# A hybrid decoder layer on eight cores: x is loaded with features on partitions, the second stage's staging and gate weights get no queue waits, and seven feed-forward weight units are loaded during attention

## The chip, the cores and the metric

One Trainium2 chip, all 8 cores, one launch. The time is the device time in microseconds of the slowest core. No core talks to another: core c computes block c of 128 tokens out of 1024, and gets tokens 0 to 128(c + 1) with zeros in front, so that every core runs the same program on 1024 rows.

## The reference

x is (1, 1024, 1024), one layer (DEPTH 1), all f32. Cut to what matters:

```python
mod = c @ w_mod + b_mod; sh1, sc1, g1, sh2, sc2, g2 = split(mod, 6)
h = rms_norm(x, norm_mix) * (1 + sc1) + sh1
u_conv, u_q, u_kv, u_gate, u_lx, u_lg = split(h @ w_in, ...)
y_conv = conformer_conv(u_conv)      # GLU, causal conv of 31 taps, LayerNorm, silu, @ conv_w_out
y_nsa = nsa_mixer(u_q, u_kv, u_gate) # compressed, selected and windowed attention, @ nsa_w_out
y_lru = rglru_block(u_lx, u_lg)      # conv of 4 taps, gates, scan, * gelu(u_lg), @ lru_w_out
gm = sigmoid(h @ w_merge + b_merge)
merged = gm_conv * y_conv + gm_nsa * y_nsa + gm_lru * y_lru
x = x + g1 * (merged @ w_out)
h2 = rms_norm(x, norm_ffn) * (1 + sc2) + sh2
a, b = split(h2 @ w_ffn_in, 2)       # 2816 wide each
x = x + g2 * ((silu(a) * b) @ w_ffn_out)
return rms_norm(x, final_norm)
```

With 1024 keys there are 16 blocks of 64 and 16 are selected, so the selected branch is causal attention over all keys.

## The kernel before, in words

**Numbers.** Products that need more than one pass of precision are made of halves: ScalarE copies a weight unit to an fp32r high half (`make_hi`, line 343), VectorE subtracts it from the raw unit, in place, for the low half (`make_low`, line 349), and TensorE makes three products (high x high, low x high, high x low). Other products are plain f32.

**Weights.** All weights but a few come in units of 128 x 1024 f32 (0.524 MB), in the order of the list `UNITS`. The SyncE queue (SP) alone loads them (`load_unit`, line 445), strictly in its program's order, into `RAWU` (9 slots) and, from the feed-forward part on, `RAWX` (4 more). `slots()` works out in advance which slot a unit gets and whose use it waits for. High halves live in `HIU` (6 slots, of which 4 are lent to other tiles from `ks` on) and `HIX` (4).

**Stage 1.** x comes as 8 tiles of 128 tokens (`load_x`, line 431), between the tiles of `mod0` (line 440, the rows of w_mod for sh1 and sc1) and the broadcast row c (`CROW`). For a tile ScalarE sums the squares (line 560), VectorE and ScalarE make the root (lines 1311, 1312, 564), VectorE scales the rows (line 1316), TensorE turns eight blocks (line 884), and both copy them to `XT`. VectorE makes the scale and shift columns by a dot of a `mod0` row with c (`mod0_cols`, line 1329). From `XT` come the plain h (`HPL`, line 1353), its high half `HH` (ScalarE, line 581) and its low half `HL` (VectorE, line 1361), in halves of 512 tokens, and TensorE makes the lx products (line 892, 192 matmuls) as the halves appear.

**Stage 2.** TensorE's order: kc, vc, ks, vs, kw, vw (`chan`, line 935; the first four 48 matmuls of 512 columns each, the windowed two of 320), and between them the gates of the recurrent block (`lru_gate(a, c)`, line 958) with weights `WAX`, of which two of four channels fit; `compress_in(0)` and `(1)` (line 970), the small `compress_out`, the turning of the values to `V`, and the conv inputs (line 993). `compress_in` reads `ST2`, which VectorE stages from PSUM (`stage`, line 1493, eight copies of 64 partitions); the half that must change partitions goes to `ST` first and from there by two DMAs of ScalarE's queue (`cross`, line 672). SP loads `WAX` 2 and 3 when the order of loads comes to them (after `w1v1` and `g1`; line 451). The recurrent block's VectorE part is `lru_conv` and `lru_scan`, its ScalarE part `lru_r`, `lru_i`, `lru_a` (two passes, the second an Exp) and `lru_root` (a Sqrt, line 665). The attention masks are finished on VectorE in `masks()`, after `own_h()`. Then come the lg and q products (line 1066) and, on VectorE, the taps of the conv.

**Attention.** Eight steps (head by head): scores (line 1106), maxima on VectorE (line 1628), exponents on ScalarE, turning (line 1115) and values (line 1127) on TensorE; every step carries one filling job, a merge gate's products (line 1066) or an output projection, whose result VectorE takes (`used`, line 1679), and some rows of the remaining modulation (`mod_row`, line 1329), which SP loads into three buffers `MP` (`load_mod_row`, line 459). SP's order inside a step is: first mod rows, two units, the other mod rows, the other units, and after steps 1 and 3 the broadcast row `b_merge` (line 468). The end of a step's VectorE work in step 4 is `small_used`, for which TensorE waits ahead of the scores of step 6.

**The rest.** The attention output's projection, gates and merge, `wo` (line 1066), the norm, then 11 rounds of the feed-forward part: 4 units `fi` (line 1049, 24 matmuls) and 2 units `fo` (line 1281, 12). The first four `fi` units have `RAWX` slots and wait for the attention output's projection (`out_nsa11`); SP loads them after `wo`.

## Time and profile before

| | us |
|---|---|
| median of 3 runs (500.89 to 503.64) | 502.96 |
| the profiled execution's own time | 504.53 |
| its span on the slowest core, number 2 | 502.8 |
| spans of the eight cores | 500.3, 488.4, 502.8, 491.9, 490.0, 492.9, 492.5, 499.8 |
| PE busy on core 2 | 445.7 |
| DVE, ACT, POOL busy on core 2 | 348.3, 220.3, 6.5 |

Engines: PE is TensorE's matmul side, DVE VectorE, ACT ScalarE, POOL GpSimd, SP SyncE with most of the DMA queues. The lines of the profile name the line of the kernel, the engine, the operation and the tiles. PEclk is the TensorE clock that was granted, as a share of full speed. In the chain of waits every piece is what the end of the execution was waiting for at that time; "issue" is time in which the engine waited for nothing that the profile shows. Busy time of another engine than the one in the chain costs nothing by itself.

### The profile page before, as it was taken

Reading aid. Unit: us, or ns where it says so; the run is one execution under the profiler, and the core shown is the slowest. Engines: PE = TensorE matmul, PEld = TensorE weight load, DVE = VectorE, ACT = ScalarE, POOL = GpSimd, SP = SyncE. Lnnn points to the kernel's source line nnn. Section 1 sums busy time; section 2 is a strip of 40 time slices with the busy share of each in tenths; the row PEclk is TensorE's granted clock in tenths of the full one; section 3 lists DMA queues with packets and bytes.
Section 4 is the critical chain, followed back from the end, with each engine's and each line's share of the span. In section 5 each row is a group of like instructions: output and inputs, shape, how many; then the busy total and the mean of one; then the engine's idle time right before and its main releaser. Section 6 shows DMA issues by size and latency. Waiting matters only on the chain.

```text
span 502.8 us, 5498 instructions; the slowest of 8 cores (488.4 to 502.8 us)
## 1 busy us (share of the span) xinstructions
PE 445.7 (89%) x1931; PEld 333.0 (66%) x1931; DVE 348.3 (69%) x647; ACT 220.3 (44%) x332; POOL 6.5 (1%) x24
## 2 busy tenths in 40 slices
PE   0466999999997399999999997999996999999994
PEld 0445888877796298655767665676443788888873
DVE  4689995564498805969976857384434789788755
ACT  3266352202463535334324331344143977577562
POOL 5000000000000000000000000000000000000000
PEclk9978989999998788889899997899997788888898
DMA  8996730418413916998379899747598599999921
GB/s 264 332 324 220 217 102 19 149 43 166 126 49 113 193 42 175 339 319 263 90 201 277 312 232 300 289 135 269 167 306 309 158 326 323 329 332 325 350 116 42
DMA packets 34571, 108.65 MB, mean 216 GB/s; under 512 B 7536, under 2 KB 8432, under 8 KB 34544
## 3 DMA queue, kind: packets, MB, share of 16 engines
q1 hardware_dynamic: 30384, 107.28, 66.9%
q10 hardware_dynamic: 4160, 1.03, 1.9%
q8 instruction: 15, 0.25, 0.2%
q14 instruction: 12, 0.10, 0.1%
HBM read 106.74 MB, written 0.52 MB: 213 GB/s over the span
## 4 chain that ended last, share of the span: by engine, by line
PE 80%; DMA 7%; DVE 7%; issue 2%; ACT 2%; SPq 0%; DVEq 0%; ACTq 0%
PE PS L1066 19%; PE PS L1049 14%; PE PS L935 10%; PE PS L892 10%; PE PS L1281 6%; PE PS L1127 4%; PE PS L993 4%; PE PS L1106 3%; DMA X<-x 3%; PE PS L958 3%; PE PS L1115 2%; DMA ST<-ST 2%; DMA WM<-mod 1%; DVE CACC L1520 1%; PE PS L970 1%
## 5 line engine op out<-in xcount | busy, mean ns | idle before, releaser
L1066 PE MATMUL PS<-RAWU,OWNH 128*128 128x512 f32 x128 | 65.4, 646 | 0.6 <-DVE GM L1679 0.6
L765 ACT ACTIVATE PT<-PS 128x512 f32<-128x512 f32 (+1 forms) x32 | 16.6, 542 | 72.8 <-PE PS L1115 72.8
L349 DVE TENSOR_TENSOR LOU<-RAWU,HIU 128x1024 fp32r<-128x1024 f32 x37 | 44.0, 1219 | 3.1 <-ACT HIU L343 3.0
L1329 DVE CUSTOM_DVE_ANT_0 MP<-MP,CROW,COLS 128x1024 f32<-128x1024 f32 x24 | 30.4, 1281 | 17.1 <-DMA MP<-mod_rest 16.9
L1066 PEld LDWEIGHTS PS<-RAWU,OWNH 128*128 128x128 f32 x128 | 24.3, 206 | 22.1 <-issue 21.1
L343 ACT ACTIVATE HIU<-RAWU 128x1024 fp32r<-128x1024 f32 x37 | 37.3, 1050 | 2.0 <-DMA RAWU<-units 2.0
L884 PE MATMUL PS<-IDENT,X 128*128 128x128 f32 x64 | 12.6, 369 | 23.9 <-DVE X L1316 23.9
L1520 DVE SCALAR_TENSOR_TENSOR CACC<-CVI,COLS,CACC 128x128 f32<-128x128 f32 x120 | 32.3, 344 | 0.0
L1127 PEld LDWEIGHTS PS<-V,PT 128*128 128x128 f32 x208 | 26.5, 192 | 8.8 <-issue 7.7
L892 PE MATMUL PS<-HH,HIU 128*128 128x512 f32 x64 | 27.6, 431 | 3.9 <-DVE HL L1361 3.8
L884 PEld LDWEIGHTS PS<-IDENT,X 128*128 128x128 f32 x64 | 10.7, 193 | 25.4 <-issue 12.9
L892 PE MATMUL PS<-HH,LOU 128*128 128x512 f32 x64 | 27.1, 424 | 0.0
L892 PE MATMUL PS<-HL,HIU 128*128 128x512 f32 x64 | 27.0, 421 | 0.0
L1127 PE MATMUL PS<-V,PT 128*128 128x64 f32 x208 | 26.2, 269 | 0.6 <-ACT PT L765 0.6
L1049 PE MATMUL PS<-HIU,H2H 128*128 128x512 f32 x52 | 22.8, 439 | 1.0 <-issue 1.0
L349 DVE TENSOR_TENSOR LOX<-RAWX,HIU 128x1024 fp32r<-128x1024 f32 x15 | 18.0, 1221 | 8.1 <-ACT HIU L343 8.1
L1049 PE MATMUL PS<-LOU,H2H 128*128 128x512 f32 x56 | 23.3, 416 | 0.0
L935 PE MATMUL PS<-HH,HIU 128*128 128x512 f32 (+1 forms) x96 | 23.2, 383 | 0.0
L1049 PE MATMUL PS<-HIU,H2L 128*128 128x512 f32 x52 | 22.7, 437 | 0.0
L349 DVE TENSOR_TENSOR LOU<-RAWU,HIX 128x1024 fp32r<-128x1024 f32 x18 | 21.2, 1218 | 1.6 <-ACT HIX L343 1.6
L1329 DVE CUSTOM_DVE_ANT_0 WM<-WM,CROW,COLS 128x1024 f32<-128x1024 f32 x16 | 20.1, 1276 | 1.6 <-DMA WM<-mod 1.6
L935 PE MATMUL PS<-HH,LOU 128*128 128x512 f32 (+1 forms) x96 | 21.2, 363 | 0.0
(255 smaller groups left out, 957.4 us busy)
## 6 DMA issues: line engine op xcount, KB each, us to landing
RAWU<-units SPq DMA_DIRECT2D x119, 512.0 KB, 6.5
MP<-mod_rest SPq DMA_DIRECT2D x24, 512.0 KB, 7.1
RAWX<-units SPq DMA_DIRECT2D x21, 512.0 KB, 6.0
WM<-mod SPq DMA_DIRECT2D x16, 512.0 KB, 11.1
X<-x SPq DMA_DIRECT2D x8, 512.0 KB, 13.7
RAWU<-mod_rest SPq DMA_DIRECT2D x8, 512.0 KB, 5.8
BM<-b_merge SPq DMA_DIRECT2D x3, 512.0 KB, 6.6
ST<-ST ACTq DMA_DIRECT2D x4, 252.0 KB, 8.4
```

What stands on the lines that cost most here:

```text
L343: act.activation(high_half(name), raw(name), ACT.Copy).then_inc(s["w_hi"], 1)
L349: dve.tensor_tensor(low_half(name), raw(name), high_half(name).bitcast(F32), ALU.subtract).then_inc(s["w_lo"], 1)
L884: last = pe.transpose(out, X[:, i, k * P:(k + 1) * P], IDENT[:])
L892: ins = pe.matmul(PS[:, c + 4 * half, :], w[:, k % 2, c * P:(c + 1) * P], h[:, k, positions(half)], start=(k == 0 and n == 0), stop=(k == ...
L935: last = pe.matmul(out, w[:, k, :], h[:, k, a:a + n], start=(i == 0), stop=(i == 3 * KT - 1))
L993: last = pe.matmul(PS[:, bank + h, 0:NCV], w[:, k, :], OWNH[:, k, :], start=(k == 0), stop=(k == KT - 1))
L1049: last = pe.matmul(out, h[:, k, :], w[:, i, cols], start=(n == 0), stop=(n == len(terms) - 1))
L1066: last = pe.matmul(out, h[:, k, :], w[:, i, :], start=(k == 0), stop=(k == nk - 1))
L1127: last = pe.matmul(PS[:, 6, br * HD:(br + 1) * HD], PT[0:m, (NG * u + k) % 2, n - 4 * k, :], v, start=(n == 0 or TILES[n - 1][0] != br), s ...
L1281: last = pe.matmul(PS[:, 6 + h, :], y[:, i % 2, f, :], w[:, 0, h * HW:(h + 1) * HW], start=(i == 0 and f == 0 and n == 0), stop=(i == NF - ...
L1329: return dve.tensor_tensor_reduce(w, w, CROW[:], 1.0, bias, ALU.mult, ALU.add, out)
L1520: ins = dve.scalar_tensor_tensor(CACC[:, c, :], src, w, CACC[:, c, :], ALU.mult, ALU.add)
```

## The change

It has three parts. (1) x is loaded turned (features on partitions) straight into `XT`; squares are taken by feature tile on ScalarE and added up over the eight tiles on VectorE; TensorE sums over the partitions with a column of ones, and spreads the reciprocal roots over all partitions as `RSB`; h is `(XT * GSC0) * RSB + GSH0` in tiles of 1024 tokens. c comes as one row of 4 KB and is spread by TensorE. x is loaded ahead of all but one `mod0` tile. `masks()` moves to the start, among the additions. (2) The staging for `compress_in` writes `ST2` directly, half on VectorE (4 copies) and half on ScalarE (4 copies), with no DMA; `WAX` has buffers for all four channels; `lru_root(c)` moves right behind `lru_a(c)` in ScalarE's order, and some copies of that order behind them; `vw` has a high half slot of its own; `stage(1)` comes after `lru_scan(1)`. (3) RAW slots for the feed-forward part are 9 + 7, placed where high halves, `RI1` and `LXT` were, high half slots 2 + 7; the first seven units (`fi00` to `fi12`) are loaded at the end of attention steps 0 to 6.

```diff
-NRLX, NHIX = 4, 4
+RAW_LATE_KB = (100, 104, 108, 112, 128, 132, 136)
+HI_LATE_KB = (176, 180, 184, 188, 140, 50.5, 54.5)
+NRLX, NHIX = len(RAW_LATE_KB), len(HI_LATE_KB)
...
-HI_SLOT, HI_BEFORE, _ = slots(SPLIT, NHI, NHIX, False, (2, 3, 4, 5))
+HI_SLOT, HI_BEFORE, _ = slots(SPLIT, NHI, NHIX, False, (4, 5))
...
+            elif u >= AT["fi00"] and table is RAW_BEFORE:
+                eng.wait_ge(*unit_used("vw"))
+                eng.wait_ge(s["lru_done"], CC)
             elif u >= AT["fi00"]:
                 eng.wait_ge(*unit_used("out_nsa11"))
...
+            load_x(0)
+            sp.dma_start(C1[:], c_d.unsqueeze(0)).then_inc(s["c_loaded"], 16)
+            for k in range(1, KT):
+                load_x(k)
+                if k == 5:
+                    load_mod0(0, (0,))
+            load_mod0(0, (1, 2, 3))
+            load_unit("lx0")
+            for b in range(1, 4):
                 load_mod0(b)
                 load_unit(f"lx{b}")
...
-                if UNITS[u] in ("w1v1", "g1"):
-                    load_wax(2 + (UNITS[u] == "g1"))
+                if UNITS[u] == "w1k0":
+                    sp.wait_ge(*unit_used("lx3"))
+                    for i in range(2):
+                        sp.wait_ge(wax_loaded[i], 16)
+                    load_wax(2)
+                    load_wax(3)
...
                 if u in (1, 3):
                     load_b_merge((u + 1) // 2)
+                if u < NRLX:
+                    load_unit(UNITS[AT["fi00"] + u])
...
+            def square(k):
+                act.wait_ge(x_loaded[X_SEM[k]], 16 * X_SEM.count(X_SEM[k]))
+                act.activation(SQ[:, k, :], XT[:, k, :], ACT.Square).then_inc(s["x_sq"], 1)
+            def h_high(k):
+                act.wait_ge(s["h_scaled"], k + 1)
+                act.activation(HH[:, k, :], HPL[:, k, :], ACT.Identity, bias=GSH0[:, k:k + 1]).then_inc(s["h_hi"], 1)
...
+            def stage_act(a):
+                act.wait_ge(*unit_used("w1k1" if a else "kc"))
+                src = flat[HD:P, 2 * HW * a:2 * HW * a + S].rearrange("p (c l o) -> p o l c", o=2, l=NL // 2)
+                for o in range(2):
+                    dst = ST2[o * HD:(o + 1) * HD, :, NCMP:2 * NCMP]
+                    for h in range(2):
+                        act.activation(dst[:, h * NL // 2:(h + 1) * NL // 2, :], src[:, o, :, h:h + NCMP], ACT.Copy).then_inc(s["st_out_act"], 1)
...
             hi("vs")
+            stage_act(0)
             lru_r(0)
             lru_i(0)
             lru_a(0)
-            cross(0)
+            lru_root(0)
             put(KALL[:, 0:S], 4, S, unit_used("ks"), "ks_out")
             lru_r(1)
             hi("kw")
-            lru_root(0)
             put(VST[:], 4, S, unit_used("vs"), "vs_out")
+            hi("vw")
             lru_i(1)
-            hi("vw")
             lru_a(1)
+            lru_root(1)
             hidden(0)
+            stage_act(1)
             put_window(KALL[:, S:], unit_used("kw"), "kw_out")
             lru_r(2)
-            lru_root(1)
             put_window(VWT[:], unit_used("vw"), "vw_out")
             lru_i(2)
+            lru_a(2)
...
             act.activation(V[:, 0:NB, :], PS[:, 4:6, :], ACT.Copy).then_inc(s["vt_out"], 1)
-            lru_a(2)
-            cross(1)
+            lru_root(2)
...
+            pe.wait_ge(s["sq_added"], KT - 1)
+            for j in range(NB):
+                last = pe.matmul(PS[:, 6, j:j + 1], SQ[:, 0, j * P:(j + 1) * P], ONES[:, 0:1], start=True, stop=True)
...
+            for j in range(NB):
+                last = pe.matmul(PS[:, 2 + j // 4, (j % 4) * P:(j % 4 + 1) * P], RSTD[:, j:j + 1].to_broadcast([P, P]), IDENT[:], start=True, stop=True)
...
+            for k in range(KT):
                 wait_unit(pe, f"lx{k // 2}")
+                pe.wait_ge(s["h_lo"], k + 1)
+                for half in range(2):
+                    for c in range(CC - half):
+                        ins = lx_products(c, k, half)
...
+            for k in range(1, 4):
+                add_squares(k)
+            masks()
+            for k in range(4, KT):
+                add_squares(k)
+            mod0_cols(0, 0, 2)
+            dve.wait_ge(s["ss_mm"], 1)
+            link(dve.tensor_scalar(RTMP, PS[:, 6, 0:NB], 1.0 / D, EPS, ALU.mult, ALU.add))
+            dve.reciprocal(RTMP, RTMP).then_inc(s["x_recip"], 1)
+            mod0_cols(0, 2, 4)
+            mod0_finish(0)
...
+            h_scale(0)
+            low("lx0")
+            h_low(0)
+            h_scale(1)
             mod0_cols(1, 0, 1)
+            h_low(1)
+            mod0_cols(1, 1, 4)
+            for b in range(1, 4):
                 mod0_finish(b)
+                h_scale(2 * b)
                 low(f"lx{b}")
+                h_low(2 * b)
+                h_scale(2 * b + 1)
+                if b < 3:
+                    mod0_cols(b + 1, 0, 1)
+                h_low(2 * b + 1)
+                if b < 3:
+                    mod0_cols(b + 1, 1, 4)
```

## Rows read from the trace of the kernel before

**Rows 1.** The page's first line.
```profile
span 502.8 us, 5498 instructions; the slowest of 8 cores (488.4 to 502.8 us)
```

**Rows 2.** Core 2 by stretch: length, busy PE PEld DVE ACT POOL, PEclk, DMA share, GB/s.
```profile
0.00:20.00 20.00, 2.28 (x10) 1.91 (x11) 8.60 (x19) 5.16 (x11) 6.53 (x24) 1.00 0.89 279
60.00:80.00 20.00, 20.00 (x81) 16.63 (x80) 17.88 (x45) 6.73 (x9) 0.00 (x0) 0.86 0.33 106
120.00:140.00 20.00, 20.00 (x83) 15.28 (x82) 11.22 (x14) 6.80 (x7) 0.00 (x0) 1.00 0.56 119
160.00:180.00 20.00, 12.21 (x70) 10.49 (x69) 13.54 (x14) 7.82 (x9) 0.00 (x0) 0.77 0.78 190
300.00:320.00 20.00, 16.73 (x65) 11.76 (x64) 12.32 (x28) 4.97 (x11) 0.00 (x0) 0.74 0.81 257
440.00:460.00 20.00, 20.00 (x82) 16.58 (x81) 15.74 (x17) 13.86 (x19) 0.00 (x0) 0.85 1.00 328
```

**Rows 3.** The chain of waits in order of time: start, us, what.
```profile
33.54 4.84 PE PS L892 x12
...
47.69 42.07 PE PS L892 x168
...
115.00 10.93 PE PS L935 x48
...
138.62 1.02 ACT VST L634
...
149.57 4.10 DMA WAX<-w_ax
...
168.20 7.61 DMA ST<-ST
175.95 6.16 PE PS L970 x32
182.11 1.72 PE PS L958 x4
183.83 9.05 PE PS L993 x64
...
195.40 10.51 PE PS L993 x64
...
276.59 1.91 PE PS L1066 x4
...
303.58 3.27 issue
```

**Rows 4.** The timeline: a square waiting for x, a dot, an operation of 1024 columns.
```profile
19.95 1.06 ACT L560 ACTIVATE JUNK<-X 128x1024 f32<-128x1024 f32 x1 [1.29 <-DMA X<-x]
...
105.75 1.28 DVE L1329 CUSTOM_DVE_ANT_0 RAWU<-RAWU,CROW,COLS 128x1024 f32<-128x1024 f32 x1
...
116.19 1.22 DVE L1467 SCALAR_TENSOR_TENSOR RI<-RI,XR 128x1024 f32<-128x1024 f32 x1 [6.81 <-ACT RI L652]
```

**Rows 5.** The timeline of stage 2: staging copies, compress_in(0), a table load.
```profile
100.67 4.96 DVE L1493 COPY ST<-PS 64x504 f32<-64x504 f32 x8 [5.22 <-PE PS L935]
...
140.13 3.73 PE L970 MATMUL PS<-ST,RAWU 128*128 128x127 f32 x32
...
185.00 1.28 ACT L665 ACT_TABLE_LOAD   x1
```

**Rows 6.** Core 2 by stretch again, columns as in rows 2.
```profile
288.00:292.00 4.00, 4.00 (x19) 2.84 (x20) 3.19 (x6) 0.00 (x0) 0.00 (x0) 1.00 0.52 101
...
480.00:484.00 4.00, 4.00 (x19) 3.34 (x18) 2.72 (x4) 3.87 (x5) 0.00 (x0) 1.00 0.29 118
```

**Rows 7.** The timeline of VectorE in attention: dots that waited for a mod row.
```profile
272.76 1.28 DVE L1329 CUSTOM_DVE_ANT_0 MP<-MP,CROW,COLS 128x1024 f32<-128x1024 f32 x1 [3.50 <-DMA MP<-mod_rest]
...
304.20 1.28 DVE L1329 CUSTOM_DVE_ANT_0 MP<-MP,CROW,COLS 128x1024 f32<-128x1024 f32 x1 [4.04 <-DMA MP<-mod_rest]
```

**Rows 8.** Waits of SP's queue: who for whom, us in total, times, longest us.
```profile
SPq L445 <- PE PS L1049: 55.6, 39, 9.2
```

More of the change, by code:

```diff
@@ L108, in slots @@
         if lent and u == AT["ks"]:
-            ring = [i for i in ring if i not in lent]
+            ring = [0, 1]
         if u == AT["fi00"]:
             more = list(range(n, n + extra))
-            ring = list(lent) + ring
-            ring = more + ring if extra_first else ring + more
-        i = ring.pop(0)
-        ring.append(i)
+            ring = more + ring if extra_first else list(lent) + more
+        if lent and u == AT["vw"]:
+            i = VW_HI
+        else:
+            i = ring.pop(0)
+            ring.append(i)
         slot[u] = i
@@ L254, in build @@
         WG = at("WG", [P, KT, 3 * HEADS], F32, 169)
-        WAX = at("WAX", [P, 2, 2, P], F32, 199.25)
+        WAXES = [at("WAX0", [P, 2, 2, P], F32, 199.25), at("WAX2", [P, 2, 2, P], F32, 108)]
+        WAX = [WAXES[c // 2][:, c % 2] for c in range(CC)]
         def col(name, i=0, n=1):
@@ L288, in build @@
         raw_loaded = [sem(f"raw_loaded{i}") for i in range(NRL + NRLX)]
-        x_loaded = [sem(f"x_loaded{i}") for i in range(4)]
+        X_SEM = (0, 0, 1, 1, 2, 2, 3, 4)
+        x_loaded = [sem(f"x_loaded{i}") for i in range(5)]
         wm_loaded = [sem(f"wm_loaded{i}") for i in range(4)]
@@ L309, in unit_used, with slot_free @@
             return s["w_mm"], PE_USED[AT[name]]
-        def slot_free(eng, name, before):
+        def slot_free(eng, name, table):
             u = AT[name]
-            if u in before:
-                last = UNITS[before[u]]
+            if u in table:
+                last = UNITS[table[u]]
                 if last.startswith("mod"):
@@ L617, in _ @@
+            act.wait_ge(s["x_recip"], 1)
+            act.activation(RSTD, RTMP, ACT.Sqrt).then_inc(s["x_rstd"], 1)
+            act.wait_ge(s["rs_mm"], 1)
+            act.activation(RSB[:, 0:HW], PS[:, 2, :], ACT.Copy).then_inc(s["rs_out_act"], 1)
+            hi("lx0")
+            for b in range(4):
+                h_high(2 * b)
+                h_high(2 * b + 1)
+                if b < 3:
+                    hi(f"lx{b + 1}")
             hi("kc")
@@ L719, in _ @@
             lru_r(3)
-            lru_root(2)
+            hidden(1)
             gate_sigmoid(0)
-            hidden(1)
             lru_i(3)
             lru_a(3)
+            lru_root(3)
             act.wait_ge(s["cout_mm"], 2)
@@ L957, in lru_gate @@
                 for half in range(2):
-                    last = pe.matmul(PS[:, 6 + half, :], WAX[:, c % 2, a, :], XR[:, c % 2, half * HW:(half + 1) * HW], start=True, stop=True)
+                    last = pe.matmul(PS[:, 6 + half, :], WAX[c][:, a, :], XR[:, c % 2, half * HW:(half + 1) * HW], start=True, stop=True)
                 last.then_inc(s["i_mm" if a else "r_mm"], 1)
@@ L1398, in _, with add_squares @@
-            h_plain(1, 0)
-            turned_x(7)
-            low("lx1")
-            h_plain(0, 1)
-            h_low(1, 0)
-            h_plain(1, 1)
-            h_low(0, 1)
-            for b in (2, 3):
-                mod0_cols(b, 0, 2)
-                if b == 2:
-                    h_low(1, 1)
-                else:
-                    h_low(2, 1)
-                mod0_cols(b, 2, 4)
+            def add_squares(k):
+                dve.wait_ge(s["x_sq"], k + 1)
+                dve.tensor_tensor(SQ[:, 0, :], SQ[:, 0, :], SQ[:, k, :], ALU.add).then_inc(s["sq_added"], 1)
+                dve.wait_ge(s["sq_added"], k)
@@ new lines, in h_scale, with h_low @@
+            def h_scale(k):
+                dve.scalar_tensor_tensor(HPL[:, k, :], XT[:, k, :], GSC0[:, k:k + 1], RSB[:], ALU.mult, ALU.mult).then_inc(s["h_scaled"], 1)
+            def h_low(k):
+                dve.wait_ge(s["h_hi"], k + 1)
+                dve.scalar_tensor_tensor(HL[:, k, :], HPL[:, k, :], GSH0[:, k:k + 1], HH[:, k, :].bitcast(F32), ALU.add, ALU.subtract).then_inc(s["h_lo"], 1)
+            link(dve.tensor_scalar(NEGB, col("valid", 0, NB), -1.0, -NEG, ALU.add, ALU.mult))
+            for k in range(1, 4):
+                add_squares(k)
@@ L1885, in lay_out @@
         own = dict(cols, valid=valid, keep=keep)
-        cores.append(dict(shared, x=x, cols=np.ascontiguousarray(np.concatenate([own[k] for k in COL], 1))))
+        cores.append(dict(shared, x_turned=x_turned, x_own=x[OWN:], cols=np.ascontiguousarray(np.concatenate([own[k] for k in COL], 1))))
     return cores
```

299 lines of the change are left out of this document (71 added, 228 removed).

## The prediction

> **What bounds the kernel now.** I read the page's first line [rows 1]: the cores take 488.4 to 502.8 us, and the time is that of the slowest, so something costs some cores up to 14 us and not others. Then the engines' busy time by stretch [rows 2]: from 60 us on TensorE (PE) is busy in every microsecond of most stretches. It isn't in 160 to 180 (12.21 of 20) and 300 to 320 (16.73 of 20), and its granted clock is low there too. Where PE is always busy the clock still differs: 1.00 at 120 to 140, 0.85 in the feed-forward part, where the DMA share is 1.00. Then the chain of waits in order of time [rows 3]: most pieces are PE, so the kernel is PE-bound, and the others are what a change can take away: in the second stage the wait for WAX (4.10 us) and for ST's copy through a DMA queue (7.61), in attention 3.27 idle at 303.58.
>
> **Stage 1 (x, norm, h, lx products).** Removed: 64 PE transposes and their copies, 8 row scalings, the roots by tile. Added: 8 squares on ScalarE (ACT), 7 additions on VectorE (DVE), 8 + 8 small matmuls and RSB's copy. The price is that nothing starts before all of x is there. Up to x's last tile 8 x 0.524 MB, one mod0 tile and COLS are queued, 4.86 MB. The first 20 us move 279 GB/s [rows 2], so they are through at 17.4 us; but X tile 3, with 4.33 MB queued up to its end (15.5 us at that rate), landed only at 19.95 [rows 4], 4.4 later. Bounds 17.4 and 21.8; I take T = 20, between them.
>
> From T: square 1.06, addition 1.22, DVE's dots 0 and 1 (2.4, starts 1.21 apart) ahead of scaling and reciprocal (0.35), root 0.2, eight broadcasting matmuls, RSB's copy 0.7, h_scale, low and h_low 1.22 each [rows 4]. No row shows those eight: two f32 matmuls of 512 columns take 1.72 [rows 3], so eight of 128 take 1.7 at that clock and 3.4 at half of it (1.2 GHz, at which PE's first 12 lx products took 4.84 where 12 later ones take 3.0). PE comes from idling, so 3.4. With the gaps between engines 13.5: lx products start at 33.5, as now (33.54).
>
> Then DVE paces them: per pair of k two h_scale, two h_low, one low and four dots are 9 x 1.21 + 0.2 = 11.1 us; PE's 42 products take 42 x 0.25 = 10.5 (168 in 42.07 [rows 3]). h_low(6) comes 3 x 11.1 after h_low(0), at 66.8; then PE has 66 products, 16.5 us, and ends at 83.3. Now it is 47.69 + 42.07 = 89.76. **Minus 6.5**; by T's bounds 4.7 to 9.1. The masks, now among the additions, hide behind x still landing; without that cover they cost two DVE operations, 2.2.
>
> **Stage 2 (kc to the conv inputs).** Up to the end of vs (138.62 [rows 3]) PE has no wait and the same work. ACT's four staging copies after kc (DVE's eight take 4.96 [rows 5], so 2.5) end 9 us before PE wants their successor's result. From there to the lg products at 205.91 are 67.3 us. What must come: five gates of 1.72, compress_in 3.7 and 6.16 (cold again), kw and vw 6.8 each (48 products of 320 columns, 512 take 10.93), small ones 2.2 (an estimate), conv 9.05 and 10.51 [rows 3, 5]: 53.8. In place of the DMA waits comes ACT's own queue, where lru_root now stands right behind lru_a and waits for DVE. First place: ACT's lru_i(1) follows hi(vw) at 140.7; DVE, after low(vw), own_h and one dot, delivers lru_v(1) at 148.4; then root 1.1, table load 1.28 [rows 5], hidden 0.5, staging 2.5, KALL's window copy 0.7: 154.7, and PE, at 152.5 by its own work, waits 2.2 before vw. Second: lru_a(2), two passes of 1.1 [rows 4] and a table load between, now stands ahead of V's copy, for which PE waits after its transposes: 5.1. Kw's two chains and small starts add 0.4. Sum 53.8 + 2.2 + 5.1 + 0.4 = 61.5. **Minus 5.8**; bounds 0 (both waits only replaced) and 11.7 (both gone). The DVE chain before the first scores hangs on PE's last gate and moves with it. WAX 2 and 3 have buffers of their own and load long ahead.
>
> **Attention.** SP issues seven units more, one at a step's end. The danger is its order. After step 3 comes b_merge, and right behind it two mod rows. The stretch from 288 to 292, where that transfer runs, moves 101 GB/s [rows 6]; the third row after it is used at 304.20 after a wait of 4.04 [rows 7]; behind it on DVE stand the gate's addition and small_used, and for that PE idles at 303.58 [rows 3]. The new unit goes in between b_merge and those rows: 0.524 MB at the feed-forward part's 328 GB/s [rows 2] is 1.6 us. **Plus 1.6** on a core that idles here; bounds 0 (it is through before the rows ask) and 7.6, a new gap: in 300 to 320 PE is busy 16.73 at clock 0.74 [rows 2], 12.4 at full clock, so 7.6 of 20 are lost.
>
> **Feed-forward.** The first seven units are there early and are split without a DMA wait, but PE is in wo and then in the norm until 390 whatever comes, so that gives nothing. From 390 SP waits for PE to free slots 39 times, 55.6 us [rows 8]: PE is the bound, at clock 0.85. 16 raw slots for 13 let the loads end 3 x 1.6 = 4.8 us earlier, and when they end, at 480, the clock is 1.00 [rows 6]. If the one makes the other, 4.8 x 0.15 = 0.7, else 0. **Minus 0.5.** Nine HI slots for ten delay one split in six by a product or two, with FH's wait behind it anyway: nothing.
>
> **Sum:** -6.5 - 5.8 + 1.6 - 0.5 = -11.2 us. The profiled execution took 504.53 (span 502.8, 1.7 around it), 1.6 above the runs' median of 502.96. So 493.3 on its own time, on the median **491.8 us**.
>
> **A page against it.** In 60 to 80 the clock is 0.86, but in 120 to 140, in the long products of stage 2, it is 1.00 [rows 2]. The Trainium skill, "TensorE: Matmul & The Clock Gate", Part 1, says that a peak-current limiter takes a die to 13/16 of the clock (0.81) once three of its cores run dense matmuls, and holds it there. By that rule the trace agrees in the feed-forward part and doesn't at 120 to 140, where all cores do the same work. It would give the rival "clock".
>
> **Rivals.**
> *Late mod rows (slower).* A core gets gaps it has not now, 7.6 each. Place: step 2, behind the other b_merge, where DVE already waits 3.50 for a row [rows 7], and step 5. It decides once a unit delays the row by more than DVE's slack: the row's dot ends at 274.0, the addition 0.7 later, and PE needs that at 276.59 [rows 3], so 1.9. Two more gaps on one core: -11.2 + 15.2 = +4.0, 507.0. For: SP's order; against: a unit costs 1.6, under the slack. Chance 0.08.
> *Stage 2 only swaps its waits*, so that part of the change doesn't do what it says: 491.8 + 5.8 = 497.6. For: two new waits found already. Chance 0.09.
> *Clock.* The four long products run at the feed-forward part's 0.85: 4 x 10.93 x 0.176 = 7.7, 499.5. Against: 1.00 now. Chance 0.08.
> *The gap goes.* The shifted timing brings the rows in time, as for the cores that now take 488: 491.8 - 1.6 - 7.6 = 482.6. Against: more traffic. Chance 0.10.
> *DMA bounds the feed-forward part*, its share being 1.00: seven units less give 7 x 1.6 = 11.2: 480.6. Against: SP's waits for PE. Chance 0.05.
> My forecast has 0.60.
>
> **Numbers.** The range, 483 to 499, takes in T (2.6 either way), most of stage 2's bounds and the swapped waits, and nearly reaches the two fast cases; the slow case and the edge of the clock case stay out. About 0.5%, 2.5 us, is what a measurement can tell from no change. Slower: the late rows, 0.08. Within: the upper edges of the swap and clock cases, 0.05. Faster: the rest, 0.87.
>
> **What the next profile would show.** First lx product at 31 to 36 us, kc's start near 83, DVE full from 35 to 70; no wait for WAX or ST; PE idle before vw and before V's last transposes, 7 us in all; lg products near 193.6; the longest waits for mod rows behind b_merge; the feed-forward part as long as now. I am wrong if kc starts after 87, if PE idles over 12 us in stage 2, or if a core shows two cold stretches in attention.

## The result and the profile after

The changed kernel takes 495.5 us (median of 4 runs, 494.09 to 497.44), the kernel before 502.86 beside it (500.89 to 503.64): a ratio of 0.986, interval 0.982 to 0.991. That is -7.4 us where -11.2 were forecast. The profiled execution took 494.8 us with a span of 493.1, against 504.53 and 502.8 before [rows 1]. Ratios, here and below, use only executions in which no die ran at a lower clock and over 1% longer than the other.

Where the time went is read by cutting each core's span at the first product of a kind: the first lx product, kc's first, the first lg product, the first scores, g1's spreading product, the first feed-forward product. Means over the eight cores, in us (the table ends at the last feed-forward product; the last 7.5 us, the final norm and the store, are the same in both):

| stretch | before | after | difference |
|---|---|---|---|
| start to the first lx product | 32.2 | 36.8 | +4.6 |
| lx products, to kc | 55.2 | 49.1 | -6.1 |
| stage 2, kc to lg | 115.8 | 109.3 | -6.5 |
| lg and q, to the first scores | 23.1 | 22.9 | -0.2 |
| attention, to g1's spread | 120.5 | 124.8 | +4.3 |
| wo and norm, to the feed-forward part | 34.5 | 34.5 | 0 |
| feed-forward part | 106.1 | 105.7 | -0.4 |

The mean span falls by 4.2, the slowest core's by 9.7. The slowest before (core 2) was one that idled in attention, and so is the slowest after (core 3): attention took 126.3 on the one and 126.6 on the other, so the slowest core doesn't see the +4.3 of the mean, which six of the eight cores pay with 4 to 9 us each; core 3 is one of them, and had been 11 us faster.

**Stage 1 after.** The timeline of DVE on core 3 from x's last tiles on (start, duration, engine, line, operation; idle time before it in brackets):
```profile
16.92 1.23 DVE L1295 TENSOR_TENSOR BS<-BS,SM 128x1024 f32<-128x1024 f32 x1
18.06 0.82 DVE L1296 TENSOR_TENSOR BW<-BW,SM 128x640 f32<-128x640 f32 x1
...
19.23 5.00 DVE L1286 TENSOR_TENSOR SQ<-SQ 128x1024 f32<-128x1024 f32 x4
24.27 1.28 DVE L1265 CUSTOM_DVE_ANT_0 WM<-WM,CROW,COLS 128x1024 f32<-128x1024 f32 x1
...
27.90 0.17 DVE L1318 TENSOR_SCALAR SM<-PS 128x8 f32<-128x8 f32 x1 [1.13 <-PE PS L845]
28.10 0.20 DVE L1319 RECIPROCAL SM<-SM 128x8 f32<-128x8 f32 x1
...
32.52 0.69 DVE L1323 COPY RSB<-PS 128x512 f32<-128x512 f32 x1 [1.66 <-PE PS L850]
```
ACT and PE in the same timeline:
```profile
20.07 1.06 ACT L562 ACTIVATE SQ<-XT 128x1024 f32<-128x1024 f32 x1 [0.17 <-DMA XT<-x_turned]
...
24.29 3.57 PE L845 MATMUL PS<-ONES,SQ 128*128 128x1 f32 x16 [14.81 <-DVE SQ L1286]
28.69 3.73 PE L850 MATMUL PS<-IDENT,SM 128*128 128x128 f32 x16 [0.83 <-ACT SM L578]
37.18 0.76 PE L858 MATMUL PS<-HH,HIU 128*128 128x512 f32 x1 [4.76 <-DVE HL L1308]
```
The last square starts at 20.07, so x was there at T = 20, as forecast. But the masks (16.92 to 19.2) push the last four additions together, which end at 24.23 and not at 22.3 (20.0 with one square and one addition behind it); and the eight products of a single column last 3.57 us, longer than the two dots that were to cover them. PE starts lx at 37.18.

**Stage 2 after.** PE's waits on core 3 from 86 to 196 us (us in all, times, longest):
```profile
PE PS L948 <- ACT V L688: 5.0, 1, 5.0
PE PS L884 <- ACT KALL L609: 0.9, 1, 0.9
```
ACT's timeline shows what it does instead:
```profile
140.57 1.28 ACT L635 ACT_TABLE_LOAD   x1
144.83 1.06 ACT L635 ACTIVATE RA<-RA 128x1024 f32<-128x1024 f32 x1 [2.97 <-DVE RA L1395]
...
147.65 2.16 ACT L644 ACTIVATE ST<-PS 64x504 f32<-64x504 f32 x4
149.84 0.70 ACT L609 ACTIVATE KALL<-PS 128x640 f32<-128x640 f32 x1
...
161.13 1.23 ACT L629 ACTIVATE RA<-LXT,SM 128x1024 f32<-128x1024 f32 x1
162.38 1.28 ACT L630 ACT_TABLE_LOAD   x1
163.67 1.24 ACT L630 ACTIVATE LXT<-LXT,SM 128x1024 f32<-128x1024 f32 x1
...
164.92 1.01 ACT L688 ACTIVATE V<-PS 128x1024 f32<-128x1024 f32 x1
```
The waits for WAX and ST [rows 3] are gone. In their place are the two that the prediction named: KALL's copy stands behind lru_root(1), which itself idles 2.97 for DVE, and V's copy behind lru_a(2).

**Attention after.** Steps are counted from 0. SP's issues at the end of step 3's loads (its queue's part of the timeline), on core 3:
```profile
277.16 0.33 SPq L467 DMA_DIRECT2D BM<-b_merge  x1
277.59 0.38 SPq L447 DMA_DIRECT2D RAWX<-units  x1
278.01 1.52 SPq L458 DMA_DIRECT2D MP<-mod_rest  x2
```
DVE's dots of the first and the third row behind them:
```profile
288.15 1.28 DVE L1265 CUSTOM_DVE_ANT_0 MP<-MP,CROW,COLS 128x1024 f32<-128x1024 f32 x1 [4.99 <-DMA MP<-mod_rest]
...
294.98 1.28 DVE L1265 CUSTOM_DVE_ANT_0 MP<-MP,CROW,COLS 128x1024 f32<-128x1024 f32 x1 [4.07 <-DMA MP<-mod_rest]
```
and the chain of waits there:
```profile
293.09 4.55 issue
297.63 4.71 PE PS L1055 x12
```
The first row behind b_merge and the unit, issued at 278.01, is waited for 4.99 us (the row beside it 0.18), and the third, which has two more units ahead of it, 4.07. The kernel before has the same two waits at this place on its core 2, 4.04 [rows 7] and
```profile
297.14 1.28 DVE L1329 CUSTOM_DVE_ANT_0 MP<-MP,CROW,COLS 128x1024 f32<-128x1024 f32 x1 [3.48 <-DMA MP<-mod_rest]
```
Now PE idles 4.55 us (3.27 before [rows 3]) ahead of the scores of step 6, and its 12 score products run cold: 4.71 us where those of other steps take 2.3 to 2.6. Much of the price is this clock, and it falls in other places too. Two stretches of core 3, columns as in the table below:
```profile
264.00:266.00 2.00, 2.00 (x6) 1.15 (x6) 1.41 (x3) 0.00 (x0) 0.00 (x0) 0.59 1.11 320
...
297.00:300.00 3.00, 2.37 (x6) 1.90 (x7) 2.71 (x7) 0.00 (x0) 0.00 (x0) 0.50 0.94 330
```
The second follows the idle stretch; ahead of the first PE was busy without a break.

**Clock after**, the table by stretch (stretch, its length, busy us and count of PE, PEld, DVE, ACT, POOL, then clock, DMA share, GB/s):
```profile
120.00:140.00 20.00, 20.00 (x97) 15.73 (x96) 12.64 (x14) 9.05 (x9) 0.00 (x0) 1.00 0.38 106
...
440.00:460.00 20.00, 20.00 (x80) 16.59 (x79) 15.88 (x17) 13.25 (x17) 0.00 (x0) 0.81 1.00 315
```
PE is always busy in both; in the feed-forward part at clock 0.81, where core 2 before had 0.85 [rows 2].

### The profile page after: what moved, and what is told of

Its sections match the earlier page's. It is cut to its first block, busy times and chain, and to the rows that moved or that the text cites. A ratio compares the mean times of both kernels' runs of the same rounds, so it can differ in the third digit from the quotient of the medians.

```text
span 493.1 us, 5340 instructions; the slowest of 8 cores (485.6 to 493.1 us)
## 1 busy us (share of the span) xinstructions
PE 438.4 (89%) x1903; PEld 325.4 (66%) x1903; DVE 343.8 (70%) x603; ACT 218.5 (44%) x314; POOL 6.5 (1%) x24
## 4 chain that ended last, share of the span: by engine, by line
PE 75%; DVE 15%; ACT 5%; issue 3%; DMA 2%; SPq 0%; DVEq 0%; ACTq 0%
PE PS L1015 19%; PE PS L998 14%; PE PS L884 10%; PE PS L1230 6%; PE PS L1076 4%; PE PS L942 4%; PE PS L1055 3%; PE PS L858 3%; DVE WM L1265 3%; PE PS L907 2%; PE PS L1064 2%; DMA XT<-x_turned 2%; DVE HL L1308 2%; DVE HPL L1303 2%; DVE CACC L1440 1%
## 5 line engine op out<-in xcount | busy, mean ns | idle before, releaser
L737 ACT ACTIVATE PT<-PS 128x512 f32<-128x512 f32 (+1 forms) x32 | 16.5, 542 | 73.1 <-PE PS L1064 73.1
L367 DVE TENSOR_TENSOR LOU<-RAWU,HIX 128x1024 fp32r<-128x1024 f32 x28 | 33.0, 1220 | 3.7 <-ACT HIX L361 3.7
L998 PE MATMUL PS<-HIX,H2H 128*128 128x512 f32 x72 | 30.6, 425 | 0.0
L998 PE MATMUL PS<-HIX,H2L 128*128 128x512 f32 x72 | 30.5, 424 | 0.0
L361 ACT ACTIVATE HIX<-RAWU 128x1024 fp32r<-128x1024 f32 x28 | 28.0, 1052 | 0.0
L367 DVE TENSOR_TENSOR LOX<-RAWX,HIX 128x1024 fp32r<-128x1024 f32 x22 | 26.0, 1219 | 1.6 <-ACT HIX L361 1.6
L567 ACT ACTIVATE HH<-HPL,SM 128x1024 fp32r<-128x1024 f32 x8 | 9.2, 1154 | 29.1 <-DVE HPL L1303 29.1
L361 ACT ACTIVATE HIX<-RAWX 128x1024 fp32r<-128x1024 f32 x22 | 22.1, 1051 | 0.0
L728 ACT ACTIVATE PB<-PB,SM 128x1024 f32<-128x1024 f32 (+2 forms) x24 | 18.3, 764 | 5.6 <-DVE SM L1537 5.6
L367 DVE TENSOR_TENSOR LOU<-RAWU,HIU 128x1024 fp32r<-128x1024 f32 x17 | 20.4, 1219 | 0.1
L884 PE MATMUL PS<-HH,HIU 128*128 128x512 f32 (+1 forms) x80 | 20.0, 392 | 0.0
```

Source lines behind the costliest of these rows:

```text
L361: act.activation(high_half(name), raw(name), ACT.Copy).then_inc(s["w_hi"], 1)
L367: dve.tensor_tensor(low_half(name), raw(name), high_half(name).bitcast(F32), ALU.subtract).then_inc(s["w_lo"], 1)
L728: act.activation(PB[:, b, a:e], PB[:, b, a:e], ACT.Exp, bias=NM[b][:, n:n + 1], scale=slope, accum_out=DEN[b][:, n:n + 1]).then_inc(s["att ...
L884: last = pe.matmul(out, w[:, k, :], h[:, k, a:a + n], start=(i == 0), stop=(i == 3 * KT - 1))
L998: last = pe.matmul(out, h[:, k, :], w[:, i, cols], start=(n == 0), stop=(n == len(terms) - 1))
```

## The experiments

They ran on three other chips, in three groups of four: e1 to e4 on one, c_before, c_after, e5 and e6 on the second, e7 to e10 on the third. There PE was granted full clock in the dense products that ran at 0.81 to 0.85 on the first chip: the lg and q stretch takes 19.9 us for 22.9. So each ratio is against the kernel before on the run's own chip. Both kernels were profiled on the second chip alone (c_before, c_after), so a stage compared with theirs is compared across chips unless the run is e5 or e6. In the table: means over the cores of the profiled execution, the number of cores whose attention took over 123.5 us (a line drawn by eye; most of them, not all, have an idle stretch of PE), and the ratio to the kernel before.

| run | first lx | kc | stage 2 | attention | cores over 123.5 | feed-forward | ratio (interval) |
|---|---|---|---|---|---|---|---|
| c_before | 32.9 | 86.6 | 112.8 | 123.0 | 4 | 103.1 (6 cores) | 1 |
| c_after | 37.1 | 86.2 | 107.4 | 126.6 | 8 | 98.7 | 0.986 (0.979 to 0.993) |
| e1_late_units | 36.9 | 86.0 | 107.4 | 121.6 | 3 | 97.8 | 0.984 (0.976 to 0.992) |
| e2_rows_first | 37.1 | 86.2 | 106.8 | 123.1 | 5 | 97.3 | 0.985 (0.978 to 0.991) |
| e3_masks_back | 36.0 | 85.1 | 111.1 | 125.3 | 6 | 96.9 | 0.995 (0.990 to 1.000) |
| e4_stage2_alone | 32.4 | 86.2 | 99.9 | 122.8 | 5 | 102.5 | 0.979 (0.974 to 0.985) |
| e5_sum_on_pe | 41.9 | 91.0 | 107.1 | 125.5 | 7 | 98.4 (6 cores) | 0.996 (0.991 to 1.000) |
| e6_copies_first | 37.5 | 86.6 | 105.1 | 127.0 | 7 | 97.0 | no interval |
| e7_old_order | 36.9 | 86.0 | 99.9 | 126.6 | 7 | 96.5 | 0.973 (0.969 to 0.978) |
| e8_parts_kept | 35.8 | 84.9 | 100.0 | 119.8 | 1 | 95.9 | 0.969 (0.963 to 0.975) |
| e9_kept_rows_first | 35.4 | 84.5 | 99.9 | 119.7 | 0 | 97.3 | 0.962 (0.958 to 0.967) |
| e10_13_slots | 36.5 | 85.6 | 107.5 | 122.8 | 4 | 101.5 | 0.991 (0.989 to 0.994) |

Feed-forward values marked (6 cores) leave out the two cores whose clock was lower. For e6 a single execution gives the time, so there is no interval.

### The measures: both kernels as they are

> The changed kernel as it is, as the measure for the runs beside it on this chip. If this chip is as the one of the first four experiments (dense products at full clock: lg part 19.9 us for 22.9), stage 2 takes 107 us, the feed-forward part 97, and the time is 484 to 488. Attention by theory A (the units delay the rows) 124 to 125 us; by rival B (they have nothing to do with it) 121.6 to 123, as in the two experiments that took units or b_merge out of the rows' way.

> The kernel before as it is, one look, as the measure for stage 2 and the feed-forward part on this chip. Expected: from kc to the lg products some 8 us more than in the changed kernel (two DMA waits of 4 and 7.6 in place of waits of 1.3 and 5.0), so 114 to 115; attention 120 to 124; the feed-forward part 102.5, as in the experiment with stage 2 alone, which has the same 13 slots, if it is the slots that pay there; 97 if not.

The ratio is the first chip's, 0.986, but it is made up otherwise: stage 2 gains 5.4 us, the feed-forward part 4.4, and attention loses 3.6. c_after's attention, 126.6 in the mean and 124.7 to 128.3 on the single cores, is above even theory A's value. c_before's stage 2, 112.8, is under the 114 to 115 expected.

### Are the late mod rows the units' doing?

e1_late_units, the changed kernel with
```diff
-                if u < NRLX:
-                    load_unit(UNITS[AT["fi00"] + u])
...
-                if not 0 <= u - AT["fi00"] < NRLX:
-                    load_unit(UNITS[u])
+                load_unit(UNITS[u])
```

> The changed kernel, with its seven feed-forward units loaded behind wo again, not during attention (the nine and sixteen slots stay). Theory A, the units that stand behind b_merge make the mod rows late and give every core a cold gap: the attention part, from the first scores to the gates' first spread, falls from a mean of 124.8 us over the cores to 120 to 121, as before the change, the waits of DVE for a mod tile on core 3 fall from 14.2 us to under 10, and the time from 495.5 to about 491. Rival B, the shorter stages ahead have moved the requests and the units have nothing to do with it: attention stays at 124 to 126 and the time at 495. Rival C, the early units pay in the feed-forward part: it grows from 105.7 us by more than 1.

DVE's waits on core 3 from 205 to 345 us, in c_after:
```profile
DVE MP L1265 <- DMA MP<-mod_rest: 20.6, 9, 5.8
```
and in e1:
```profile
DVE MP L1262 <- DMA MP<-mod_rest: 9.0, 3, 4.3
```
Six of nine waits go on this core. Core 0 keeps more: 11.3 us in 4 waits for 12.4 in 7. Attention falls by 5.0 in the mean (by 3.7 beside e3, which has the units and ran on e1's chip), to 0.6 above theory A's value, and three cores are over 123.5 for eight. The feed-forward part gets no longer (97.8 for 98.7): rival C falls, the early units buy nothing there. But the time, 0.984, can't be told from 0.986, because cores 0, 2 and 6 stay at 124.9 to 127.1 in attention and the slowest core sets the time. So the units' part is shown in the stages and not in the time of this run.

Over all profiled executions the count says the same. With the units behind b_merge (the first chip's after, c_after, e3, e5, e6, e7) 41 of 48 cores are over 123.5; with none in attention (the first chip's before, c_before, e1, e4, e8, e9, e10) 19 of 56 (e2, which moves b_merge, is in neither). Counted by what PE does, an idle stretch of over 1.5 us, it is 42 of 48 and 17 of 56, and each of these stretches lies ahead of the scores of step 6.

The same executions show what a core pays. In attention PE idles 4.9 us in the mean with the units and 2.8 without, and a further 7.1 and 3.9 us are lost to the granted clock (mostly stretches at half of full speed, the lower of TensorE's two levels, 1.2 and 2.4 GHz). Together that is 5.4 us, for a stage some 4.5 longer (126.0 for 121.4). So the units' effect is shown, and the larger part of it comes through the clock. Some cores are over 123.5 by the clock alone: the first chip's core 0 before has 127.3 with no idle stretch over 1.5 us.

e2_rows_first keeps the units and moves b_merge:
```diff
                     if n == 1:
+                        if u in (2, 4):
+                            load_b_merge(u // 2)
...
-                if u in (1, 3):
-                    load_b_merge((u + 1) // 2)
```

> The changed kernel, with b_merge asked for after the first two mod rows of the next step and not ahead of them; the seven units stay where they are. Theory A, what makes the rows late is all that stands ahead of them in SP's queue (b_merge, a raw x tile, a unit): with b_merge behind two of them the cold gap goes on every core, attention falls from a mean of 124.8 us to 116 to 119 (the shortest of before was 116.8), and the time to 487 to 490. Rival B, the wait moves on: b_merge itself is now late for its merge, or the third row of the step is as late as now: attention stays within 1.5 us of 124.8. Rival C, what makes them late is the pace of each row's own transfer, then attention falls by less than 3.

Attention is 3.5 below c_after's and 2.2 below e3's on the same chip, and core 3 waits for 7.9 us in 3 places. That is short of theory A, which wanted every core's gap gone; five cores stay over 123.5. On its own chip the fall is that of rival C, under 3, and the cores of this run alone spread from 118.2 to 127.1. That b_merge's place matters is not shown by this run.

### The masks

e3_masks_back:
```diff
-            for k in range(1, 4):
-                add_squares(k)
-            masks()
-            for k in range(4, KT):
+            for k in range(1, KT):
                 add_squares(k)
...
             own_h()
+            masks()
```

> The changed kernel, with the masks built where they were, behind own_h. Theory A, the masks lie on the path in stage 1, because the additions that they displace end after x's last tile: the first lx product starts 1.9 us earlier (mean over the cores 36.8 to 34.9), kc's first as much (85.9 to 84.0); in stage 2 DVE has 2.2 us more ahead of lru_v, so that stage is up to 2 longer, and the time stays within 2 us of 495.5. Rival B, my forecast: the masks hide behind x still landing: the first lx product moves by less than 0.5, and stage 2 gets up to 2 longer, the time 495 to 498.

The first lx product comes 1.0 earlier than in e1 and e2 on the same chip (36.0 for 36.9 and 37.1): the masks do lie on the path, with half of the 1.9 of theory A, and my "hidden" was wrong. Stage 2 pays 3.7 to 4.3, not 2. The ratio is 0.995 for c_after's 0.986, with intervals that overlap, so that the time is worse is likely and not shown. PE's waits there, core 3:
```profile
PE PS L948 <- ACT V L688: 5.0, 1, 5.0
PE PS L884 <- ACT KALL L609: 3.6, 1, 3.6
```
The second was 1.3 in e1. The two DVE operations delay lru_v(1), and with lru_root(1) standing ahead of KALL's copy on ACT, PE waits for them. The waits add 2.3; about 2 more are lost to the granted clock, which falls to 0.5 behind this wait too. In e8, with the masks in the same place and the old order on ACT, stage 2 takes 100.0: there they cost nothing.

### Stage 2: buffers and copies, or order?

e4_stage2_alone is the kernel before with these parts of the change alone (cut):
```diff
-        WAX = at("WAX", [P, 2, 2, P], F32, 199.25)
+        WAXES = [at("WAX0", [P, 2, 2, P], F32, 199.25), at("WAX2", [P, 2, 2, P], F32, 108)]
...
             hi("vs")
+            stage_act(0)
...
-            cross(0)
...
             hidden(0)
+            stage_act(1)
...
-            cross(1)
```

> The kernel before, with two parts of the change alone: WAX in four buffers, and the staging of the compressed keys by copies of DVE and ACT with no DMA; x's layout, the order of ACT's work otherwise and the late units are as before. Theory A, stage 2's gain is that of the two DMA waits: from kc's first product to the first lg product a mean of 115.8 us falls to 108 to 111, stage 1 and attention stay (87.4 and about 120 to 121), and the time falls from 502.9 to 494 to 498. Rival B, the gain needs ACT's new order (lru_root ahead of hidden, the mask's parts) as well: stage 2 falls by less than 3. Rival C, attention grows by what stage 2 gains, since its requests come at other times: attention 124 or more, the time above 500.

It does better than theory A: 99.9 us, the same within 0.1 on all eight cores, where c_before on another chip has 112.8, and a ratio of 0.979. That is 7.5 less than the changed kernel's stage 2 on this chip (107.4 in e1, which leaves it alone). PE waits once, and no longer:
```profile
PE PS L1004 <- ACT V L720: 1.4, 1, 1.4
```
Rival B is reversed: the new order isn't needed for the gain, it costs more than half of it (7.5 of 112.8 - 99.9 = 12.9). In stage 2 two parts of the change are worth more than the whole of it; in the time, 0.979 against 0.986, the intervals overlap. Attention, 122.8, is not longer than c_before's 123.0, so rival C falls.

e6_copies_first moves three things in the changed kernel's order:
```diff
             lru_a(1)
-            lru_root(1)
             hidden(0)
-            stage_act(1)
             put_window(KALL[:, S:], unit_used("kw"), "kw_out")
             lru_r(2)
+            lru_root(1)
+            stage_act(1)
...
             lru_i(2)
-            lru_a(2)
...
+            lru_a(2)
             lru_root(2)
```

> The changed kernel with three places of ACT's order alone changed: hidden(0) and KALL's window copy ahead of lru_root(1) and stage_act(1), and V's copy ahead of lru_a(2). Theory A, those two places make both of PE's new waits (1.3 before vw and 5.0 before V's last transposes): they go, and from kc to the lg products it takes 100 to 101.5 us for 107, as in the experiment with stage 2 alone (99.9 at the old order); the time falls by 5 to 7. Rival B: lru_root(1) and the staging come late instead, DVE's scan or PE's compress product wait, and the stage falls by less than 2.

A mixed result: the stage takes 105.1, 2.3 less. The first wait is gone, V's is 1.4 for 5.0, and a new one of 2.9 has come (core 3):
```profile
PE PS L942 <- ACT V L691: 2.9, 1, 2.9
PE PS L948 <- ACT V L687: 1.4, 1, 1.4
```
L691 is V's window copy, which I had left behind lru_root(2); ACT waits 3.78 us there for DVE with the copy behind it. The time doesn't show the 2.3: e6's profiled execution took 482.67 us, c_after's 482.66. DVE's second staging stayed behind its scan here.

e7_old_order puts back the whole order of stage 2 on ACT, and DVE's second staging ahead of its scan:
```diff
             lru_a(0)
-            lru_root(0)
             put(KALL[:, 0:S], 4, S, unit_used("ks"), "ks_out")
             lru_r(1)
             hi("kw")
+            lru_root(0)
...
             lru_a(1)
-            lru_root(1)
             hidden(0)
             stage_act(1)
             put_window(KALL[:, S:], unit_used("kw"), "kw_out")
             lru_r(2)
+            lru_root(1)
```

> The changed kernel with stage 2's order on ACT and DVE as it was before (each lru_root later, V's copies ahead of lru_a(2) and lru_root(2), DVE's second staging ahead of its scan); buffers, copies, slots and units are the changed kernel's. Theory A, PE's waits of stage 2 are those of ACT's order alone: from kc to the lg products it takes 99.5 to 101 us for 107.4, with one wait of 1.4 left, and the time falls by 6 to 8, to a ratio against the kernel before of 0.970 to 0.975. Rival B, the experiment with stage 2 alone had its 99.9 from the masks or from stage 1's layout: 103 to 107. Rival C, attention gives back what comes earlier: the stage is short and the time falls by less than 4.

99.9 us again, with one wait of 1.4, and a ratio of 0.973 for 0.986. ACT at the place of the first wait:
```profile
142.95 0.37 ACT L653 ACTIVATE HID<-PS,SM 128x126 f32<-128x126 f32 x1
143.35 2.17 ACT L644 ACTIVATE ST<-PS 64x504 f32<-64x504 f32 x4
147.25 0.70 ACT L609 ACTIVATE KALL<-PS 128x640 f32<-128x640 f32 x1 [1.74 <-PE PS L884]
...
151.40 1.06 ACT L635 ACTIVATE RA<-RA 128x1024 f32<-128x1024 f32 x1
```
Now ACT waits for PE before KALL's copy, and not PE for ACT; the root comes after it with nothing left to wait for. Theory A is shown, with one addition: PE's new waits in stage 2 come from the order alone, that of ACT and of DVE's second staging, which e7 puts back together. Of the 7.5 us the waits themselves are 4.9 (6.3 to 1.4). Most of the rest is the clock behind them, on c_after's core 3:
```profile
164.00:168.00 4.00, 2.59 (x13) 2.59 (x14) 3.49 (x4) 3.69 (x6) 0.00 (x0) 0.71 0.02 6
```
In e7 the clock is 1.00 all through the stage. Attention stays at 126.6 with its gaps, since the units are still there.

### The sum of squares on PE

e5_sum_on_pe:
```diff
-            for j in range(NB):
-                last = pe.matmul(PS[:, 6, j:j + 1], SQ[:, 0, j * P:(j + 1) * P], ONES[:, 0:1], start=True, stop=True)
+            for k in range(KT):
+                pe.wait_ge(s["x_sq"], k + 1)
+                for half in range(2):
+                    last = pe.matmul(PS[:, 6 + half, :], ONES[:], SQ[:, k, positions(half)], start=(k == 0), stop=(k == KT - 1))
...
+            dve.reciprocal(RSB[:], RSB[:]).then_inc(s["x_recip"], 1)
```

> The changed kernel, with x's squares summed over partitions and tiles at once by 16 products with a matrix of ones as each tile comes, in place of seven additions on DVE, eight products of one column and eight broadcasting products. Theory A, the chain behind x's last tile (additions, small products, root, broadcast: 17 us from 20.0 to 37.2) sets stage 1: the first lx product starts at 30 to 32 us for a mean of 36.8, kc's first as much earlier (80 to 81.5), and the time falls by 4 to 6. Rival B: DVE's pace, with masks and dots now behind it, gives part of it back: kc starts at 83 to 85. Rival C: PE, cold at that point, becomes late with the 16 products, so that the first lx product still starts after 34.

Theories A and B both miss: the first lx product comes at 41.9, 4.8 later. The chain of waits on core 3:
```profile
19.87 7.74 PE PS L844 x18
...
27.64 1.24 DVE RSB L1308
...
28.89 6.55 DVE RSB L1309
```
The 16 products have two passes each. They start at 11.2 and run without a break until 27.6, six us behind the last square (21.4):
```profile
11.20 16.40 PE L844 MATMUL PS<-SQ,ONES 128*128 128x512 f32 x32
```
That is rival C's outcome, but only in part its reason. The first five passes start some 0.85 us apart, the later ones 0.43, the pace at which a gate's four passes take 1.72 at full clock [rows 3]. A cold PE costs some 2.5 us; 32 passes at 0.43 would still take 13.8. And what no theory had: with the sum in all partitions the reciprocal has 1024 columns and not 8, and takes 6.55 us, 5.3 times the scaling of the same tile in the row above it.

### The slots in the feed-forward part

e10_13_slots is e1 with
```diff
-RAW_LATE_KB = (100, 104, 108, 112, 128, 132, 136)
+RAW_LATE_KB = (100, 104, 108, 112)
```

> The changed kernel with the seven units loaded behind wo, as in the first experiment, and with 13 raw slots in the feed-forward part for its 16. Theory A, the slots pay on a chip whose dense products run at full clock: the feed-forward part grows from 97.8 us to 101 to 103, as in the kernel before (102 to 104 there). Rival B, my forecast for a slower clock: PE is the bound and three slots are worth under 1 us: 97 to 98.8; the difference to the kernel before then lies elsewhere.

101.5 us for 97.8 (on another chip; e8, which has 16 slots and ran beside e10, has 95.9): theory A. The stretch from 440 to 460 on core 3, in e10 and in e1:
```profile
440.00:460.00 20.00, 17.28 (x76) 13.71 (x76) 16.90 (x18) 14.38 (x18) 0.00 (x0) 1.00 1.01 339
...
440.00:460.00 20.00, 18.03 (x77) 14.38 (x76) 13.54 (x15) 12.47 (x16) 0.00 (x0) 0.92 0.66 202
```
In e10 PE is busy for 17.28 of 20 at full clock with the DMA share at 1.01, so the loads bound this stretch; with 16 slots they are running out by then (0.66). Three more slots give back 3.7 us. On the first chip, at 0.81, PE is busy throughout (above), and the whole change gave 0.4 in the mean there. The Trainium skill, "TensorE: Matmul & The Clock Gate", Part 1, has a die taken to 13/16 of the clock once three of its cores run dense matmuls, and held there while the load lasts: the first chip's 0.81 agrees, and the 1.00 here, with eight cores in the same products, doesn't. The measurement decides, and what it decides here is which resource bounds a stage.

### The kept parts together

e8_parts_kept is e7 with the edits of e1 and e3; e9_kept_rows_first is e8 with that of e2.

> The changed kernel with stage 2's order as before, masks behind own_h, and the seven units loaded behind wo: what is left of the change is x's layout, the WAX buffers, the staging copies and the slots. If the parts add up: kc 85.2, stage 2 99.9, attention 121 to 123, feed-forward 97 to 98: mean span 466 to 468, slowest 471 to 473, the time 473 to 476 and the ratio against the kernel before 0.963 to 0.970. If they don't (attention longer again because its requests come earlier, or masks late for the scans in stage 2), attention is over 124 or stage 2 over 102 and the time 478 or more.

> The same as the experiment with the kept parts, and b_merge asked for after two mod rows. Theory A, b_merge delays the rows even without the units: attention falls by 1.5 to 4 us below that run's, to 118 to 120, and the time by 2 to 3. Rival B, without the units ahead the rows come as early as they can, and the third row of each step sets the waits whatever stands ahead: attention within 1 us of that run's.

By stage the parts add up. e8: kc at 84.9, stage 2 100.0, attention 119.8 with one core over 123.5, and a ratio of 0.969, at the edge of the expected range. e9: attention the same (119.7), so its rival B holds in the mean: without the units b_merge's place moves nothing that can be seen, though no core has a gap left. Four of its cores lose 3.4 to 5.1 us to a clock of 0.5 from 296 or 297 on, with no idle stretch ahead of it, and take 120.7 to 122.5. Its ratio, 0.962, and e8's have overlapping intervals, and so have e8's and e7's (0.973). All three beat the kernel before, by 2.7 to 3.8%, and the changed kernel's 0.986 by 1.3 to 2.4.

## Why the prediction was right, and where it missed

The time lay inside the range. That the sum came near is in part luck: stage 1 gave 3.2 less than forecast and the feed-forward part 1.8 less, stage 2 gave 2.2 more and attention cost 1.3 less on the slowest core. Over all cores the gain is only 4.2 us.

The sum, step by step, with the slowest cores (core 2 before, core 3 after) and in brackets the means over the cores:

**Stage 1: -6.5 forecast, -3.3 measured (-1.5).** This is the step that failed. T was right (20), and so was the pace of DVE (11.35 us per pair for 11.1) and the tail of 66 products (15.25 us; 16.5 counted). What was mis-sized is the chain from T to the first lx product, 17.1 us for 13.5: "the masks hide behind x still landing" is wrong, since DVE ends its additions 1.9 later than counted (e3 gives 1.0 back in the mean); the products of one column last 3.57, which adds 1.3 beyond the dots; small starts make the rest. The broadcasting products, which no row had shown, took 3.73 for my 3.4, the value at half clock; their weight loads last 333 ns for 188 in stage 2's products, though the clock column prints 1.00 there.

**Stage 2: -5.8 forecast, -8.0 measured (-6.5).** The mechanism was right: both DMA waits gone, both of ACT's waits where they were forecast. The first was smaller (0.9 for 2.2), the second 5.0 for 5.1, and compress_in(1), which I had left cold at 6.16, took 4.33, and the second conv chain 9.22 for 10.51. "Stage 2 only swaps its waits" didn't happen, but it was half true: e4 and e7 show that the new waits, with the low clock behind them, cost 7.5 us.

**Attention: +1.6 forecast, +0.3 measured (+4.3).** The place and the cause were right: the unit between b_merge and the rows (e1), and PE's idle stretch there grew by 1.3 (3.27 to 4.55). The step failed in whom it hits: I priced a core that already idles, and put 0.08 on new gaps. The gaps came on six of the eight cores; but they came on cores that had been up to 14 us faster, so that the rival's +15.2 on one core didn't happen: none took over 126.6. Its argument against, that a unit's 1.6 us stays under a slack of 1.9, was worked out at step 2 on a core that already idles later. At step 2 it held, as no core has an idle stretch there; it says nothing of the cores whose slack ran out ahead of step 6.

**Feed-forward: -0.5 forecast, +1.3 measured (-0.4).** The mean agrees as a number; no run on this chip shows its cause. The slowest core's clock there is 0.81 for 0.85, which goes with its +1.3. The rival "DMA bounds it" was wrong on this chip. On the others the loads do bind with 13 slots (e10), but what pays is the slots, 3.7 us. Loading seven units early, for which the rival had 11.2, gives nothing there (e1).

These make -9.7 against the profiled execution of before. The medians differ by 7.4: the forecast took 1.6 off for a profiled execution above its median, and after the change it is below it (494.8 for 495.5). So 1.5 of the missing 3.8 us are the steps above, and the rest is within the interval of the ratio, which is 0.9% or 4.6 us wide. "Clock" didn't happen: 120 to 140 is at 1.00 as before. Of the checks named, stage 2's idle time (5.9 us of the 7), lg (194.4 for 193.6) and the rows behind b_merge held. kc at 86.3 is 3 past the forecast place and just short of the 87 that was to mean wrong; the first lx product (37.2, outside of 31 to 36) missed. The sign "two cold stretches in attention" did show, on core 3 from 264 and from 295 and on four others. It was no sign of the change: in the kernel before, core 0 has four and core 2 two.

What stays open: why 17 of 56 cores have an idle stretch with no unit in the way, what lowers the clock where PE was busy ahead of it, and which of the two edits between e7 and e8 (units, masks) would be enough. No run separates the transfers that compete in those microseconds.

## What to carry to other kernels

Take a change apart before keeping it: buffers and copies that remove a DMA wait, and a new order of the engine beside them, can have opposite signs: here they were worth 12.9 us in stage 2, and the order took 7.5 of it back. Price a wait of the bounding engine with the low clock behind it: in both stages the clock took a good part of the loss. In an in-order queue, put a copy that the bounding engine waits for ahead of anything that waits on a third engine, and prefetches behind whatever is due soon. When the slowest of several cores sets the time, cost a delay on the cores that are free of it as well: it may level them up unseen.

## What the hardware showed that was not expected

Reciprocal on DVE: 0.20 us for 8 columns, 6.55 us for 1024 in 128 partitions, where an addition of that size takes 1.23. The Trainium skill, "VectorE: DVE Perf Modes", in the walkthrough of the 8-slice pipeline, has it as an iterative divide with a repeat count of 8; these rows agree that it is far dearer by the column.

Products of a single column are not free on a cold PE: 8 of them, f32, in 16 passes, took 3.57 us, about as long as 8 of 128 columns (3.73). Both have a weight load of 333 ns for each pass, where those of stage 2's products last 188, and this is how the cold PE is known (line, then ns min/median/max of one):
```profile
L845 PEld LDWEIGHTS PS<-ONES,SQ x16: 288/333/338, 24.3 to 27.4; 128*128 128x128 f32 x16
...
L907 PEld LDWEIGHTS PS<-XR,WAX x32: 186/188/223, 97.0 to 183.7; 128*128 128x128 f32 x32
```
The clock column prints 1.00 from 24 to 32. So a clock of 1.00 at the start of an execution is to be held against the durations.

One program, chips that differ: the same dense products on eight cores were granted 0.81 on one chip and 1.00 on three others, and at 1.00 the loads bound part of the feed-forward stage (e10), where at 0.81 PE was busy throughout from 400 to 460.
